# A two-layer decoder trunk on 8 cores: queries turned one product later, norm rows loaded later, three small jobs moved from VectorE to ScalarE

## What was changed

- In the list, `("qt",)` (turn the queries) now comes behind `("gemm", 10, 0)` (the first products of the values) on all engines.
- The two norm rows are loaded once the second half of the next layer's input is turned, `("h1t", 1)`, and no longer once the last probabilities are turned, `("ptr", 7)`.
- The first tap of the convolution, the skip products and the scaling of the probabilities are made on ScalarE, at the same places in the list. VectorE keeps the reciprocal of the row sums and tells ScalarE when it is there.

```
-            ... ("knorm",), ("qt",), ("gemm", 10, 0),
+            ... ("knorm",), ("gemm", 10, 0), ("qt",),
...
                 if half == 0:
-                    pool.wait_ge(psum_ready, READY[("ptr", AH - 1)])
+                    pool.wait_ge(psum_ready, READY[("h1t", 1)])
...
# ScalarE
             def xc_out():
                 for h in range(MH):
-                    act_e.wait_ge(conv_step, 3 * MH + h + 1)
+                    act_e.wait_ge(conv_step, 2 * MH + h + 1)
                     nc.scalar.activation(xc[:, h, :], conv[:, h, :], ACT.Silu).then_inc(xc_ready, 1)
+                for h in range(MH):
+                    act_e.wait_ge(xc_ready, h + 1)
+                    last = nc.scalar.activation(xs[:, h, :], xc[:, h, P * OWN:T], ACT.Copy, scale=col("skip", h))
+                last.then_inc(skip_ready, 1)
+
+            def conv_begin(j):
+                if j:
+                    return
+                for h in range(MH):
+                    after_emptied(act_e, ("bx", h))
+                    act_e.wait_ge(bx_pad, 1)
+                    nc.scalar.activation(conv[:, h, :], bx[:, h, 0:T], ACT.Identity, bias=col("conv_b", h),
+                                         scale=col("conv_w", h)).then_inc(conv_begun, 1)
...
+            def probs_scaled(h):
+                act_e.wait_ge(p_inverse, h + 1)
+                nc.scalar.activation(probs[:, h % 3, :], probs[:, h % 3, :], ACT.Copy, scale=rs[:, 1, h:h + 1]).then_inc(
+                    p_ready, 1)
...
# VectorE
             def conv_tap(j):
...
-                    if j == 0:
-                        after_emptied(dve, ("bx", h))
-                        dve.wait_ge(bx_pad, 1)
-                        v_e.tensor_scalar(conv[:, h, :], bx[:, h, 0:T], w, col("conv_b", h), ALU.mult,
-                                          ALU.add).then_inc(conv_step, 1)
...
+                    if j:
+                        if j == 1:
+                            dve.wait_ge(conv_begun, h + 1)
+                        else:
+                            dve.wait_ge(conv_step, MH * (j - 2) + h + 1)
...
-            def skip():
-                for h in range(MH):
-                    dve.wait_ge(xc_ready, h + 1)
-                    last = v_e.tensor_scalar(xs[:, h, :], xc[:, h, P * OWN:T], col("skip", h), None, ALU.mult)
-                last.then_inc(skip_ready, 1)
...
             def probs_norm(h):
                 after_emptied(dve, ("s", h))
-                link(v_e.reciprocal(rs[:, 1, h:h + 1], rs[:, 0, h:h + 1]))
-                v_e.tensor_scalar(probs[:, h % 3, :], probs[:, h % 3, :], rs[:, 1, h:h + 1], None, ALU.mult).then_inc(
-                    p_ready, 1)
+                v_e.reciprocal(rs[:, 1, h:h + 1], rs[:, 0, h:h + 1]).then_inc(p_inverse, 1)
```

More of the change, by code:

```diff
@@ L86, in plan @@
             ("gemm", 7, 2), ("split", 9), ("cum",), ("mv", 3), ("gemm", 7, 3), ("mqk",), ("gemm", 8, 0),
-            ("split", 10), ("arow",), ("gemm", 9, 0), ("adv", 2, 1, 1), ("knorm",), ("qt",), ("gemm", 10, 0),
+            ("split", 10), ("arow",), ("gemm", 9, 0), ("adv", 2, 1, 1), ("knorm",), ("gemm", 10, 0), ("qt",),
             ("mod", 2), ("bzt",), ("gemm", 10, 1), ("split", 11), ("azt",), ("kt", 0), ("kt", 1), ("kt", 2),
@@ L307, in build @@
         h_hi_ready, h_exact, h_ready = sem("h_hi_ready"), sem("h_exact"), sem("h_ready")
-        conv_step, xc_ready, skip_ready = sem("conv_step"), sem("xc_ready"), sem("skip_ready")
+        conv_begun, conv_step, xc_ready, skip_ready = (sem("conv_begun"), sem("conv_step"), sem("xc_ready"),
+                                                       sem("skip_ready"))
         gate_abs, gate_ln, lf_ready, m_rows, guard_ready = (
@@ L313, in build @@
         sq_summed, qk_var, qk_ln, qk_ready = sem("sq_summed"), sem("qk_var"), sem("qk_ln"), sem("qk_ready")
-        max_ready, p_ready = sem("max_ready"), sem("p_ready")
+        max_ready, p_inverse, p_ready = sem("max_ready"), sem("p_inverse"), sem("p_ready")
         y_exact, y_hi_ready, y_ready = sem("y_exact"), sem("y_hi_ready"), sem("y_ready")
@@ L1095, in _ @@
                   "part": lambda w, a: split_hi(w, a, a + 1), "gemm": evacuate,
-                  "xc": xc_out, "mq": mq_out, "mqk": mqk_out, "mnt": sums_turned_out, "mnv": sums_values_out, "mv": mv_out, "gates": gates_out, "gtok": gate_log,
+                  "conv": conv_begin, "xc": xc_out, "mq": mq_out, "mqk": mqk_out, "mnt": sums_turned_out, "mnv": sums_values_out, "mv": mv_out, "gates": gates_out, "gtok": gate_log,
                   "mcol": guard, "mb": m_exps, "mpv": num_out, "mstat": m_rsqrt, "knorm": qk_rsqrt, "kt": kt_out,
-                  "qt": qt_out, "bzt": bzt_out, "azt": azt_out, "s": softmax_exp, "ptr": probs_out, "y": y_high,
+                  "qt": qt_out, "bzt": bzt_out, "azt": azt_out, "s": softmax_exp, "p": probs_scaled, "ptr": probs_out, "y": y_high,
                   "x1": x1_rsqrt, "h1t": h1_high, "early": early_load, "ada": ada_sums_out, "vnorm": v_rsqrt, "z1t": z1_out})
@@ L1267, in conv_tap @@
                     w = col("conv_w", 4 * j + h)
-                    if j == 0:
-                        after_emptied(dve, ("bx", h))
-                        dve.wait_ge(bx_pad, 1)
-                        v_e.tensor_scalar(conv[:, h, :], bx[:, h, 0:T], w, col("conv_b", h), ALU.mult,
-                                          ALU.add).then_inc(conv_step, 1)
-                    else:
-                        dve.wait_ge(conv_step, MH * (j - 1) + h + 1)
+                    if j:
[3 more added lines that the diff above has]
+                            dve.wait_ge(conv_step, MH * (j - 2) + h + 1)
                         v_e.scalar_tensor_tensor(out=conv[:, h, :], in0=bx[:, h, j:j + T], scalar=w, in1=conv[:, h, :],
                                                  op0=ALU.mult, op1=ALU.add).then_inc(conv_step, 1)
-            def skip():
-                for h in range(MH):
-                    dve.wait_ge(xc_ready, h + 1)
-                    last = v_e.tensor_scalar(xs[:, h, :], xc[:, h, P * OWN:T], col("skip", h), None, ALU.mult)
-                last.then_inc(skip_ready, 1)
             def gates_add():
@@ L1487, in _ @@
                   "split": split_lo, "part": lambda w, a: split_lo(w, a, a + 1), "gemm": evacuate,
-                  "conv": conv_tap, "xc": skip, "gtok": gates_add,
+                  "conv": conv_tap, "gtok": gates_add,
                   "lf": log_forget, "cum": a_cols, "arow": running_max, "mcol": m_exponent, "mst": weights_out,
```

## The program it belongs to

```
for layer in range(2):
    shift, scale, gate = split(silu(c) @ ada_w[layer] + ada_b[layer], 3)
    h = rms_norm(x, ln_g[layer]) * (1 + scale) + shift
    y = even_mixer(h) if layer == 0 else odd_mixer(h)
    x = x + gate * y

# even mixer
aq, ak, av, az, bx, bz = split(h @ w_in)
ya = softmax(rms(aq) @ rms(ak).T / 8, causal) @ av * silu(az)     # 8 heads of 64
xc = silu(causal_conv4(bx) + conv_b)                             # four taps
hb = layer_norm(mlstm(xc @ wq, xc @ wk, bx @ wv, gates)) * out_g
yb = (hb + skip * xc) * silu(bz)
y  = concat(ya, yb) @ w_out
# odd mixer
u, v, z = split(h @ w_in)
v = layer_norm(gelu(v)) * c_ln_g + c_ln_b                        # the norm rows
y = (gelu(u) * (tril(ws) @ v + bs) * silu(z)) @ w_out
```

## The kernel as it stood

| what | before |
|---|---|
| median of 3 runs | 242.26 us (240.48 to 255.44) |
| profiled execution | 241.39 us, span of the slowest core 239.7 us |
| TensorE products, busy | 217.6 us (91%) |
| VectorE / ScalarE busy | 159.7 us (67%) / 110.7 us (46%) |
| first tap on VectorE | 4 instructions, 541 ns each |
| skip products on VectorE | 4 instructions, 287 ns each |
| softmax scaling on VectorE | 8 instructions, 559 ns each |
| norm rows | 2 loads of 512 KB, 14.2 us from issue to landing, the first issued at 171.28 us |
| DMA from 175 to 187 us | 98% busy, 283 GB/s |
| DMA from 187 to 198 us | fully busy, 336 GB/s |
| longest waits of TensorE after the first 40 us | 1.3 us on ScalarE (L934), 0.8 us on the high parts (in two waits), 0.6 us on the low parts (in two waits) |

### One profiled run, no edit

One profiled execution on the slowest core, in us unless ns is written; L12 is line 12 of the kernel. 1 busy time (PEld: TensorE's weight loads), 2 busy tenths in 40 slices (PEclk: granted clock), 3 DMA queues, 4 the chain that ended last, 5 costly groups with the idle time before them and its releaser, 6 DMA issues.

```text
span 239.7 us, 3260 instructions; the slowest of 8 cores (234.6 to 239.7 us)
## 1 busy us (share of the span) xinstructions
PE 217.6 (91%) x1173; PEld 150.6 (63%) x1173; DVE 159.7 (67%) x324; ACT 110.7 (46%) x191; POOL 30.7 (13%) x58
## 2 busy tenths in 40 slices
PE   0197899999999999999799999999999979999993
PEld 0044477788888584588587979786888346534240
DVE  0349711985759956699887997899978688520412
ACT  2382303653553423469337957435374476423100
POOL 4599200300200000000000020000200000062000
PEclk9998579988888889999899998899998899888899
DMA  5999999999789995939989049618999999999701
GB/s 151 279 331 347 321 356 345 345 332 350 258 226 333 371 351 204 298 108 310 283 267 299 22 145 267 246 45 240 328 217 327 374 315 343 343 331 349 301 0 44
DMA packets 9551, 64.12 MB, mean 268 GB/s; under 512 B 1088, under 2 KB 1216, under 8 KB 2240
## 3 DMA queue, kind: packets, MB, share of 16 engines
q1 hardware_dynamic: 7920, 56.89, 71.4%
q10 hardware_dynamic: 1008, 4.94, 6.3%
q0 software_dynamic: 608, 2.10, 3.5%
HBM read 63.66 MB, written 0.26 MB: 267 GB/s over the span
## 4 chain that ended last, share of the span: by engine, by line
PE 70%; DMA 16%; DVE 7%; ACT 2%; SPq 1%; issue 1%; DVEq 0%
PE bank L585 41%; PE bank L633 10%; DMA raw<-ada_first 10%; DMA raw<-weights 6%; PE bank L735 3%; DVE ada_row L1187 2%; PE bank L822 2%; PE bank L717 2%; PE bank L793 2%; PE bank L778 2%; PE bank L530 2%; DVE bank L1403 1%; PE bank L547 1%; SPq L399 1%; PE bank L727 1%
## 5 line engine op out<-in xcount | busy, mean ns | idle before, releaser
L1119 DVE TENSOR_TENSOR low<-raw,w_hi 128x1024 fp32r<-128x1024 f32 x40 | 47.3, 1225 | 7.0 <-ACT w_hi L868 6.9
L585 PE MATMUL bank<-w_hi,h_hi 128*128 128x512 f32 x112 | 47.8, 427 | 0.6 <-DVE low L1119 0.6
L585 PE MATMUL bank<-low,h_hi 128*128 128x512 f32 x112 | 46.1, 411 | 0.0
L585 PE MATMUL bank<-w_hi,h_lo 128*128 128x512 f32 x112 | 45.9, 410 | 0.0
L868 ACT ACTIVATE w_hi<-raw 128x1024 fp32r<-128x1024 f32 x40 | 40.1, 1057 | 11.3 <-PE bank L585 8.0
L585 PEld LDWEIGHTS bank<-w_hi,h_hi 128*128 128x128 f32 x112 | 22.6, 202 | 8.2 <-issue 3.4
L585 PEld LDWEIGHTS bank<-low,h_hi 128*128 128x128 f32 x112 | 22.6, 202 | 4.9
L585 PEld LDWEIGHTS bank<-w_hi,h_lo 128*128 128x128 f32 x112 | 22.7, 202 | 4.0
L868 ACT ACTIVATE ada_row<-bank 128x256 f32<-128x256 f32 (+1 forms) x12 | 5.5, 455 | 32.3 <-PE bank L822 16.2
L1187 DVE SCALAR_TENSOR_TENSOR ada_row<-raw,c_pad,ada_row 128x512 f32<-128x512 f32 x28 | 19.0, 744 | 0.0
L633 PE MATMUL bank<-raw,bx_kt 128*64 128x512 f32 x64 | 16.2, 647 | 0.2 <-ACT bx_kt L868 0.2
(11 more groups left out here) (255 smaller groups left out, 345.4 us busy)
## 6 DMA issues: line engine op xcount, KB each, us to landing
raw<-weights SPq DMA_DIRECT2D x28, 1024.0 KB, 14.8
raw<-ada SPq DMA_DIRECT2D x16, 1024.0 KB, 10.5
raw<-ada_first SPq DMA_DIRECT2D x8, 1024.0 KB, 22.4
act<-x_t SPq DMA_DIRECT2D x2, 1024.0 KB, 9.6
act<-weights ACTq DMA_DIRECT2D x1, 1024.0 KB, 5.9
act<-ln_gb POOLq DMA_DIRECT2D x2, 512.0 KB, 14.2
pt_a<-weights ACTq DMA_DIRECT2D x1, 1024.0 KB, 21.4
vals_probs<-weights ACTq DMA_DIRECT2D x1, 1024.0 KB, 11.6
```

The source lines that it names most:

```text
L585: last = pe.matmul(b[:, :], lhs, rhs, start=first and i == 0 and n == 0, stop=final and i == KH - 1 and n == 2)
L1119: return v_e.tensor_tensor(dst, whole, hi.bitcast(F32), ALU.subtract)
```

## Timing with the edit

The kernel now needs 1.4% more time.

The kernel after takes 244.09 us (243.21 to 245.19, 4 runs) against 241.37 us for the kernel before (239.65 to 255.44, 4 runs); ratio 1.0142, 95% interval 1.0101 to 1.0183. Ratios, and the medians given with the experiments where a ratio stands beside them, leave out executions in which a die ran longer at a lower clock, such as the 255.44 us of the kernel before, which stands at 240.48 us without it. The kernel after is slower by 1.4%, about 3.4 us, inside the stated range of 239.5 to 245.0 us and on the side that was forecast, but by several times the 0.2 to 0.6 us that the sum gave.

A forecast was written before the change was run, and what follows sets the result against it. TensorE, busy 217.6 of 239.7 us, was taken to set the time; queries -0.5, scaling +1.6 and norm rows -0.5 summed to +0.6 us, 242.9 us, stated as 242.5 us for the clock, range 239.5 to 245.0.

The forecast's parts named there:

- the sum: Whole kernel: -0.5 + 1.6 - 0.5 = +0.6 us, giving 242.9 us, stated as 242.5 us.
- Scaling, heads 4 and 5: Softmax scaling on ScalarE, behind its copy of the turned sums: head 5 turned by about 160.2 us, +1.2 us.
- Scaling, head 7: Softmax scaling behind the copy of head 6's turned probabilities: TensorE, which waited 0.35 us, waits 0.4 more, +0.4 us.
- Queries: TensorE's 1.32 us wait before the queries' turn: value products fill it, turned keys limit the gain, -0.5 us.
- the clock gives part of a pause back: TensorE's clock recovers part of a pause, so 242.5 us was stated for the summed 242.9 us.
- Norm rows: Second layer's weights land earlier with rows away from 171 to 185 us; rows land near 208: perhaps -0.5 us.
- First tap and skip products: Convolution's first tap and skip products moved to ScalarE, which has room: 0 us.

## Afterwards

### Why the prediction was right in its range and wrong in its size

**The main cause.** The change makes the kernel 1.4% slower (ratio 1.0142) for two reasons: the scaling of the probabilities on ScalarE, and the later place of the queries' turn, behind which TensorE's clock falls. With the scaling back on VectorE and the queries back in their old place the loss is gone: 230.56 us against 231.92 of the kernel before on that chip (ratio 0.9955). With the scaling left on ScalarE and the queries back it is 232.92 us, so the scaling costs 2.4 us, the larger part; with the queries left late and the scaling back it is 232.16 us, so the queries cost 1.6 us. That the two add up in the full change was not confirmed on one chip, and it depends on the norm rows: with these loaded early the two together cost only 0.8% (ratio 1.0126 with both, 1.005 with neither, in two sets of runs).

**Scaling, heads 4 and 5: right.** I had ScalarE come to them only behind its copy of the turned sums and gave +1.2 us. The stretch of TensorE's work that holds them grew from 1.83 to 3.05 us, +1.22, and in the kernel after TensorE waits 0.84 us for the first of them. An engine works in order: the scaling needs only VectorE's reciprocal, there about 2 us earlier, but waits for a copy that waits for TensorE. On VectorE nothing of that kind stood ahead of it.

**Scaling, head 7: right mechanism, too small.** I gave +0.4 us. The wait grew from 0.35 to 1.37 us on the slowest core, because the copy of head 6's turned probabilities (0.60 us) and the scaling (0.71 us) now stand in a row on ScalarE between two turns that TensorE makes back to back; the stretch from the first attended values to this turn grew from 2.1 to 3.0 us. A further 0.35 us came earlier, from first matrix-memory weights to turned sums (19.25 to 19.6 us), which I had not counted. Together that is 1.2 + 0.9 + 0.35 = 2.45 us, against 2.4 measured and 1.6 forecast.

**Queries: the failed step.** I wrote that the turned keys come next, that about 0.5 us of the 1.3 us pause ahead of the queries is kept, and that the clock gives part of a pause back. The next product that needs VectorE is not the keys' turn but the modulation columns, which stand before it. The 1.3 us wait for ScalarE became a wait for VectorE there, 1.4 us at full clock and 0.5 to 0.7 us on most cores of the measured pair. At full clock nothing was kept: from the small turns ahead of the last product before the queries (`arow` in the list) to the turned keys TensorE needs 12.2 us with the queries in either place, as long as its clock holds. Only in the measured pair did cores 4 and 7, partly at a clock of 0.81, gain 0.2 to 0.3 us (12.4 us for 12.7).

But the pause had stood between long groups of products, and now stands among small ones: the turned queries, the pause, eight products of one column, four turns. Behind it the granted clock fell to 0.50 on many cores (four of eight in the kernel after, six of eight with the later queries alone) and stayed there for 3 to 4 us of long products, and then the same work takes 13.7 us, 1.5 us more. So the term has the wrong sign: +1.6 us for -0.5. That the clock gives part of a pause back, worth 0.4 us in the forecast, no run shows; here a pause cost more through the clock than its own length. That the small products are what brings the fall is argued: no run takes them away from the pause. In four traces with the queries in their old place no core fell there; in six with a later place 3 to 7 of eight did. The slowest core of the profiled execution did not fall: it needed 12.9 us there at a clock of 0.81, where before it had 1.00 and 12.2 us. So in the measured pair the fall's share is mixed with that level of the clock, and the 1.6 us rest on the other chip.

The Trainium skill, page "TensorE: Matmul & The Clock Gate", section "What's actually happening", has TensorE's clock in one of two states, 1.2 GHz when it was idle and 2.4 GHz when busy. On these two levels the trace agrees: the rows show 0.50 and 1.00, and products of 512 columns 0.43 and 0.23 us apart. But the lower one came behind pauses of at most 1.5 us, with TensorE otherwise at work, and on the chip of the measured pair the rows show a third level, 0.81, with 0.26 us; there the measurement decides.

**Norm rows: right sign, hidden.** I gave -0.5 us. Where TensorE comes early enough, it is more: with only the first tap and the skip products moved and the rows early, the kernel was at ratio 1.005 (1.0005 to 1.0095), and with the rows late as well, in another set of runs, at 0.9955 (0.9926 to 0.9985). With the rows early all eight cores waited 0.6 to 3.9 us for the second layer's modulation weights; late, that wait is gone and a smaller one takes its place, 0.2 to 1.3 us on most cores, for an early block of weights that travels at the same time as the rows. In the measured pair little is left to gain: four cores of the kernel before have that wait, of 0.3 to 1.5 us, its slowest core has none, and from the turn of head 7 on the stretches changed by -0.2 and +0.1 us. The rows landed at about 214.5 us, not near 208 as I had it; GpSimd waited for them, TensorE did not.

The Trainium skill, page "Trainium Kernel Development and Optimization", section "Key Constraints", says that transfers issued from the three queues run on the same 16 DMA engines and interleave. The trace agrees: the early block took 14.6 us from issue to landing beside the rows, and 11.6 us in the kernel before, where the rows went earlier.

**First tap and skip products: not nothing.** I gave 0, as ScalarE has room. Alone they were at ratio 1.005 (1.0005 to 1.0095). The skip products, 1.26 us in a row, stand on ScalarE ahead of squares that VectorE waits for; VectorE comes 0.9 us later to the gates and TensorE loses 0.4 us, in every trace with these products on ScalarE and the clock at 1.00 there. On ScalarE the first tap takes 806 ns for 541 on VectorE, the skip product 388 for 287. Where the rest of the 0.5% comes from, if it is more than noise, stays open.

What held the time in the range was its width, not the sum.

### What to carry to other kernels

Work moved to a less busy engine joins that engine's order. Ask for each piece what stands ahead of it there and whether that waits for the consumer itself: here eight scalings of 0.7 us on an engine busy 46% cost 2.4 us, since some landed behind copies of TensorE's own products. And ask what the moved piece itself now stands ahead of: 1.26 us of skip products held up a chain over two engines and cost TensorE 0.4 us.

A pause of TensorE is worth filling only if what sets its end moves too; follow the next consumer of the slow chain first. And see what the pause will stand between: a pause among long products cost its own length, the same pause among small ones cost 1.5 us more through the clock on each core that fell, though no run shows that the small products are the reason.

### What the runs showed of the hardware that was not expected

- The granted clock fell to 0.50 for 3 to 4 us behind a pause of only 0.6 to 1.5 us, when turns and one-column products lay around it. With a pause of 1.3 us between groups of 512-column products no core fell to 0.50, in four traces of eight cores.
- The fall is not certain: with the later queries alone, six cores of one launch had it and two had not, with the same instructions and the same 1.37 us pause; in the kernel after, four of eight. What decides was not found.
- A longer pause gives the same: where the wait for the modulation weights was 3.9 us, core 7 showed 0.53 and 0.61 in the 2 us stretches from 182 and from 184 us.
- A scaling of 128x512 took 729 ns on ScalarE and 536 to 559 on VectorE.
- On the chip of the measured pair the clock stood at 0.81 for stretches of up to 45 us in both kernels, with products of 512 columns 0.26 us apart; on the chip of the single changes this level shows in no trace.
